# A two-block transformer kernel: key and query transposes of the attention stages moved into the linear panels ahead of them

## The chip, the cores and the metric

One NeuronCore of a Trainium2 chip runs the kernel. The metric is the device time of one execution in microseconds (us), lower is better. TensorE (PE) does the matrix products and the 128x128 transposes; VectorE (DVE), ScalarE (ACT) and GpSimd (POOL) work beside it; SyncE (SP), ACT and POOL issue the DMAs. PSUM has eight banks of 128 partitions by 512 floats, called bank 0 to bank 7 here.

## The reference, cut to what matters

Two blocks of two layers each work on 512 tokens of width 2048 in float32. Each layer is a normalisation, a wide input projection, several kinds of attention or gating on slices of it, and an output projection.

```
first block, 2 layers:  proj = rms_norm(x) @ w_in            # 512 x 5952
  A: 8 query heads on 2 key heads of 128, norm and rotation, softmax over all 512 keys
  B: 4 heads of 128+64, keys and queries from low-rank products cq @ w_uq, ckv @ w_ukv
  C: 4 heads of 128, softmax over a 2-D neighbourhood with a bias table
second block, 2 layers: proj = modulated rms_norm(x) @ w_in_2
  sliding window attention: 16 heads of 64 on 4 key heads, window 128, a sink per head
  spatial gating, gated linear attention in chunks of 64
each layer:             x + rms_norm(concat(gated outputs) @ w_out)
```

## The kernel before

**Order of the work.** Each engine has its instruction list written out by hand, and the lists meet only at counting semaphores. A projection is cut into panels of 512 output columns. In a panel, PE runs eight groups j = 0 to 7 (`panel`, L624); a group takes 256 of the 2048 input rows and is 24 products of 512 columns: for two k-tiles and four token tiles, high input by low weight, high by high, low by high (L644 to L646). All four token tiles accumulate in banks 0 to 3 (`LIN`). Ahead of group j PE waits at L631 for `lo_done`, which DVE raises once it has made the low half of that group's weights.

**How weights arrive.** SP loads a group's weights into `stage`, a ring of two (L480). ACT copies them rounded into `whi` (`split_hi`, L1032). DVE subtracts and writes `wlo` (`split_lo`, L1368); both rings hold four groups. SP may refill a slot of `stage` once DVE has made `wlo` from it. DVE's list for a panel (`panel`, L1386) is, for j = 2 to 7, the split of group j, then a hook `between(j)`, then, in panels that carry it, a pair of multiply-adds for the modulation vector of the second block (`mod_pair`, L1371, L1378 and L1383, on 512 KB blocks that POOL loads into a ring of two, L2174), and then the splits of groups 0 and 1 of the next panel with two more such pairs.

```
for j in range(LEAD, ND):
    split_lo(blk, l, p, j, width)
    ...
    if between:
        between(j)
    if mod is not None:
        mod_pair(l, mod, j - LEAD)
```

PE's own hook `between(j)` comes after the products of group j (L653).

**The end of a panel.** ACT and DVE empty the banks. Where the panel is a gate (panels 3, 8, 7 and 11 of the first block, 3 to 6 of the second), ACT takes tanh of each bank into one of two buffers `tanh_tmp` (L1082), and DVE multiplies it with the bank into Y (L1433); four such pairs run one after the other.

**The attention stages.** They stand between panels: C after panel 3, A after panel 8, B after panel 11, the sliding one (`swa`) after panel 6 of the second block. A stage opens with jobs (`job`, L671; `pair_job`, L807): PE transposes four 128x128 tiles of keys or queries into a bank, and DVE copies the bank to SBUF (`take_job`, L1494 and L1496; L1830, L1832). Jobs of the first block alternate between banks 0 and 1 (`JOB`), those of the sliding stage use bank 0 alone; both are linear banks, so PE waits until the gates are done (`banks_free`, L730). C has eight jobs ahead of its first score, A four, B seven of this kind (then products of the low-rank weights), the sliding one four. After them come units of 128 queries of a head: a score product (L689, banks 4 and 5), the row maximum on DVE (L1518, L1520), exp on ACT (L1153), four transposes of the probabilities (L698, banks 2 and 3), their copy (L1161), the value product (L707, banks 6 and 7), and the finish on DVE (L1537). In A and the sliding stage the query job of the next head is done at the head boundary.

**Which transposed queries lie where.** `qT_c`, `qT_a` and `qT_p` have four slots; slots 0 and 1 share their place with `tanh_tmp`. Head h lies in slot h modulo 4.

## Time and profile before

| | us |
|---|---|
| median of 3 runs | 3665.43 |
| lowest, highest run | 3655.36, 3665.99 |
| the profiled execution | 3658.3 |
| its span, first to last instruction | 3656.6 |
| mean granted TensorE clock | 0.978 |

In rows of the timeline the first number is the start in us from the start of the span, the second is the time covered, then engine, line of the kernel, operation, what is written and read, the shape and the count; brackets tell how long the engine sat idle before it and what ended that. PEclk is 1.00 where TensorE was granted its full 2.4 GHz and 0.50 where it was granted 1.2 GHz.

### The profile page before, as it was taken

What the parts mean: (1) busy time and instruction counts of PE and PEld (TensorE: products, weight loads), DVE (VectorE), ACT (ScalarE), POOL (GpSimd) and SP (SyncE); (2) the same over time, 40 slices, a digit from 0 to 9 for tenths busy, and PEclk for the clock granted to TensorE, in tenths of its full rate; (3) what the DMA queues carried; (4) which work ended last, traced back from release to release, by engine and by line L of the source; (5) the groups of instructions that cost most, each with busy time, mean ns of one, the idle gap of its engine ahead of it and who ended that gap; (6) DMA issues with size and microseconds to landing.
All of it is one profiled execution on the core that took longest, in us unless ns stands there. A gap on an engine that the chain in (4) does not pass through costs nothing.

```text
span 3656.6 us, 49927 instructions
## 1 busy us (share of the span) xinstructions
PE 3497.8 (96%) x17069; PEld 2807.3 (77%) x17069; DVE 1837.9 (50%) x3318; ACT 1128.3 (31%) x1810; POOL 152.2 (4%) x218
## 2 busy tenths in 40 slices
PE   7999999999999999999998999999997999999998
PEld 6878878678787887876876887787786888778786
DVE  5555765445665566554455324546625332625543
ACT  3232242142323223323324223432423222522431
POOL 1101001001110100000010000000000000000000
PEclk9999999999999999999998999999998999999999
DMA  7636316035663541330544332231333333032142
GB/s 269 210 96 194 114 30 205 29 116 184 211 216 121 169 149 58 119 115 24 187 148 140 98 95 60 61 104 35 139 103 108 100 95 97 19 95 92 53 150 98
DMA packets 183840, 430.28 MB, mean 118 GB/s; under 512 B 18166, under 2 KB 25777, under 8 KB 177240
## 3 DMA queue, kind: packets, MB, share of 16 engines
q1 hardware_dynamic: 151144, 298.11, 25.5%
q0 software_dynamic: 28992, 104.43, 9.3%
q10 hardware_dynamic: 3504, 25.22, 1.7%
q8 instruction: 108, 1.77, 0.2%
q14 instruction: 92, 0.75, 0.1%
HBM read 406.61 MB, written 24.75 MB: 118 GB/s over the span
## 4 chain that ended last, share of the span: by engine, by line
PE 88%; DVE 6%; DMA 2%; issue 2%; ACT 1%; DVEq 0%; ACTq 0%; SPq 0%; POOLq 0%
PE bank L644 23%; PE bank L646 23%; PE bank L645 23%; PE bank L689 4%; PE bank L707 3%; PE bank L681 2%; PE bank L698 2%; PE bank L668 1%; PE bank L844 1%; PE bank L822 1%; DMA wmod<-in_w_mod 1%; PE bank L833 1%; PE bank L677 1%; PE bank L898 1%; PE bank L885 1%
## 5 line engine op out<-in xcount | busy, mean ns | idle before, releaser
L644 PE MATMUL bank<-wlo,act_hi 128*128 128x512 f32 (+1 forms) x3968 | 1550.7, 391 | 7.8 <-DVE zone L1415 4.3
L646 PE MATMUL bank<-whi,act_lo 128*128 128x512 f32 (+1 forms) x3968 | 1537.4, 387 | 0.0
L645 PE MATMUL bank<-whi,act_hi 128*128 128x512 f32 (+1 forms) x3968 | 1536.3, 387 | 0.0
L1368 DVE TENSOR_TENSOR wlo<-stage,whi 128x1024 fp32r<-128x1024 f32 (+1 forms) x496 | 598.0, 1210 | 797.2 <-ACT whi L1032 795.4
L1032 ACT ACTIVATE whi<-stage 128x1024 fp32r<-128x1024 f32 (+1 forms) x496 | 514.9, 1048 | 1463.1 <-PE bank L646 796.6
L644 PEld LDWEIGHTS bank<-wlo,act_hi 128*128 128x128 f32 x3968 | 746.4, 188 | 179.5 <-issue 21.2
L646 PEld LDWEIGHTS bank<-whi,act_lo 128*128 128x128 f32 x3968 | 745.9, 188 | 152.4
L645 PEld LDWEIGHTS bank<-whi,act_hi 128*128 128x128 f32 x3968 | 746.6, 188 | 146.1
L1383 DVE SCALAR_TENSOR_TENSOR macc<-wmod,csil,macc 128x512 f32<-128x512 f32 x360 | 269.8, 749 | 108.5 <-DMA wmod<-in_w_mod 78.8
L2174 POOL DMA_DIRECT2D wmod<-in_w_mod x192 | 136.9, 713 | 1734.6 <-DVE macc L1383 1708.3
L707 PE MATMUL bank<-zone 128*128 128x128 f32 x1024 | 134.6, 275 | 0.0
L707 PEld LDWEIGHTS bank<-zone 128*128 128x128 f32 x1024 | 124.3, 192 | 0.0
L1161 ACT ACTIVATE zone<-bank 128x512 f32<-128x512 f32 x128 | 76.4, 597 | 123.7 <-PE bank L698 123.4
L1554 DVE TENSOR_TENSOR Y<-bank,zone 128x512 f32<-128x512 f32 (+1 forms) x64 | 43.2, 691 | 126.4 <-ACT mprod L1205 69.2
L689 PE MATMUL bank<-zone 128*128 128x512 f32 x192 | 98.8, 599 | 5.8 <-ACT zone L1153 3.9
L698 PEld LDWEIGHTS bank<-ident,zone 128*128 128x128 f32 x512 | 61.7, 141 | 53.5 <-issue 50.2
L1433 DVE SCALAR_TENSOR_TENSOR Y<-zone,bank 128x512 f32<-128x512 f32 (+1 forms) x64 | 43.5, 687 | 104.8 <-ACT zone L1082 102.8
L668 PE MATMUL bank<-ident,Y 128*128 128x128 f32 x384 | 59.4, 289 | 26.4 <-DMA Y<-in_x 15.1
L698 PE MATMUL bank<-ident,zone 128*128 128x128 f32 x512 | 78.8, 277 | 0.0
L668 PEld LDWEIGHTS bank<-ident,Y 128*128 128x128 f32 x384 | 49.2, 149 | 38.3 <-issue 21.3
L1471 DVE SCALAR_TENSOR_TENSOR act_lo<-bank,act_hi 128x512 fp32r<-128x512 f32 x64 | 41.8, 684 | 51.9 <-ACT act_hi L1110 51.9
L1181 ACT ACTIVATE zone<-bank,nmx 128x257 f32<-128x257 f32 (+1 forms) x128 | 56.1, 447 | 18.0 <-DVE nmx L1843 18.0
(231 smaller groups left out, 2448.4 us busy)
## 6 DMA issues: line engine op xcount, KB each, us to landing
stage<-in_w_in SPq DMA_DIRECT2D x352, 512.0 KB, 3.7
wmod<-in_w_mod POOLq DMA_DIRECT2D x192, 512.0 KB, 4.5
stage<-in_w_out SPq DMA_DIRECT2D x128, 512.0 KB, 4.1
out<-Y ACTq DMA_DIRECT2D x20, 1024.0 KB, 5.5
zone<-out SPq DMA_DIRECT2D x4, 4096.0 KB, 14.2
stage<-in_w_in SPq DMA_DIRECT2D x16, 320.0 KB, 3.6
Y<-in_x ACTq DMA_DIRECT2D x4, 1024.0 KB, 9.6
rpb_tiles<-rpb_pad POOLq DMA_DIRECT2D x16, 224.0 KB, 7.6
```

Source lines behind the costliest of these rows:

```text
L644: pe.matmul(out, hi_x, lo_w, start=(k == 0), stop=False)
L645: pe.matmul(out, hi_x, hi_w, start=False, stop=False)
L646: mm = pe.matmul(out, lo_x, hi_w, start=False, stop=(k == KC - 1))
L668: tr = pe.transpose(XP[k % 4][:, tok(t)], src[:, t, tok(k)], ident[:, :])
L689: mm = pe.matmul(SCORE[u % 2][:, 0:P * len(range(TT))], lhs, rhs, start=(r == 0), stop=(r == len(parts) - 1))
L698: mm = pe.transpose(TURN[u % 2][:, tok(kt)], probs[:, u % 4, tok(kt)], ident[:, :])
L707: mm = pe.matmul(OUTB[u % 2][:, 0:HD], probsT[:, u % 4, tok(n)], br["v"](i // 4, kt), start=(n == 0), stop=(n == len(tiles) - 1))
L1032: act.activation(whi[:, j % RH, :, 0:width], stage[:, j % RS, :, 0:width], ACT.Copy)\
L1161: act.activation(probsT[:, u % 4, 0:w], TURN[u % 2][:, 0:w], ACT.Copy).then_inc(pt_done.sem, 1)
L1368: dve.tensor_tensor(wlo[:, j % RH, :, 0:width], stage[:, j % RS, :, 0:width], whi[:, j % RH, :, 0:width].bitcast(F32), ALU.subtract).then_ ...
L1383: dve.scalar_tensor_tensor(out=macc[:, :], in0=wmod[:, i % 2, k % 2, :], scalar=csil[:, k:k + 1], in1=macc[:, :], op0=ALU.mult, op1=ALU.ad ...
L2174: pool.dma_start(wmod[:, i % 2, :, :], src.rearrange("o (a p) n -> p (o a) n", p=P))\
```

## The change

Jobs of four stages move into the panel ahead of the stage, into banks that the panel does not use, and the head-to-slot map is rotated by two, so that heads 0 and 1 lie in the slots that `tanh_tmp` does not cover.

- C (panel 3): PE does job k after group k + 1, for k = 0 to 5 (four keys, two queries), into banks 4 and 5; after the last of them it transposes the other two query heads into banks 6 and 5, which ACT copies out once the gates are done. DVE takes job 0 and job 1 at j = 2 and job j - 1 at j = 3 to 6. The wait for free linear banks comes after the second score.
- A (panel 8): PE does the two key jobs after group 5 and the first query job after group 6; DVE takes them at j = 6 and j = 7. Later query jobs stand after the second score of each head.
- B (panel 11): three of the four jobs on `cq_b` go behind group 6, into banks 4 to 6; ACT copies them out after the gates.
- Sliding (panel 6): PE does four jobs after groups 2 to 5 into banks 4 and 5; DVE takes them at j = 3 to 6. Later query jobs are done two heads ahead. The score and output banks are exchanged.

```diff
-        PAIR_SCORE, PAIR_TURN, PAIR_OUT, PAIR_JOB = [bank[2:4], bank[4:6]], bank[6], [bank[7], bank[1]], bank[0]
+        PAIR_SCORE, PAIR_TURN, PAIR_OUT, PAIR_JOB = [bank[4:6], bank[6:8]], bank[2], [bank[3], bank[1]], bank[0]
+        EARLY = bank[4:7]
+        LATE_C = [bank[6], bank[5]]
...
-            return [(qT_c[:, h, tok(t)], kT_c[:, h, :])]
+            return [(qT_c[:, (h + 2) % 4, tok(t)], kT_c[:, h, :])]
...
+        C_EARLY, A_EARLY, P_EARLY = C_H + 2, A_KV + 1, 4
+        def job_bank(n):
+            side = 1 <= n < 1 + C_EARLY + A_EARLY
+            return (SIDE if side else JOB)[n % 2]
...
             def attention(blk, l, br, turned=None, more=None, opened=None, second=None):
...
+                    if turned and i % 4 == 0 and i < n:
+                        turned(i // 4)
+                    if i == 1 and second:
+                        second()
                     if i < n:
                         score(blk, l, br, i)
+                    if i == 1 and opened:
+                        opened()
+                    if more and i % 4 == 1 and i < n:
+                        more(i // 4)
...
-                for n, jb in enumerate(JOBS_C):
-                    job(0, l, BR_C["j0"] + n, jb)
-                pe.wait_ge(job_ev.sem, job_ev.at(0, l, BR_C["j0"] + 8))
-                attention(0, l, BR_C)
+                def turns_c(j):
+                    if 1 <= j <= C_EARLY:
+                        job(0, l, j0 + j - 1, JOBS_C[j - 1])
+                    if j == C_EARLY:
+                        for h in range(2):
+                            if h == 1:
+                                pe.wait_ge(job_ev.sem, job_ev.at(0, l, j0 + C_EARLY - 1))
+                            apart(pe)
+                            for t in range(TT):
+                                mm = pe.transpose(LATE_C[h][:, tok(t)], JOBS_C[C_EARLY + h][1][t], ident[:, :])
+                            mm.then_inc(qc_turned.sem, 1)
+                panel(0, l, 3, row=2, between=turns_c)
+                def opened_c():
+                    banks_free(l, 4)
+                    pe.wait_ge(mod_ev.sem, mod_ev.at(0, l, 3))
+                def second_c():
+                    pe.wait_ge(qc_out.sem, qc_out.at(0, l, 2))
+                attention(0, l, BR_C, turned_c, None, opened_c, second_c)
...
+                def turns_a(j):
+                    if j == 5:
+                        pe.wait_ge(prep.sem, prep.at(0, l, A_READY + 1))
+                        job(0, l, i0, JOBS_AK[0])
+                        job(0, l, i0 + 1, JOBS_AK[1])
+                    if j == 6:
+                        job(0, l, i0 + 2, JOBS_AQ[0])
+                panel(0, l, 8, between=turns_a)
...
+                def turns_b(j):
+                    if j == 6:
+                        pe.wait_ge(prep.sem, prep.at(0, l, BTM_READY + 1))
+                        for r in range(3):
+                            apart(pe)
+                            for t in range(TT):
+                                mm = pe.transpose(EARLY[r][:, tok(t)], cq_b[:, t, tok(r)], ident[:, :])
+                            mm.then_inc(cq_turned.sem, 1)
+                panel(0, l, 11, row=8, between=turns_b)
...
             def swa(l):
+                    if i == 1:
+                        banks_free(l, 7, 1)
+                    if i % 4 == 2 and hp + 2 < S_H // 2:
+                        pair_job(l, J_QT + hp + 2)
...
+                def turns_p(j):
+                    if j == 2:
+                        pe.wait_ge(prep.sem, prep.at(1, l, S_READY + 1))
+                    if 2 <= j < 2 + P_EARLY:
+                        pair_job(l, J_KT + j - 2)
+                panel(1, l, 6, between=turns_p)
...
                 in_panel(l, 3, take_tanh(), row=2)
+                for t in (2, 3):
+                    act.wait_ge(lin_free[t].sem, lin_free[t].at(0, l, 4))
+                for h in range(2):
+                    _, _, _, dst, scale = JOBS_C[C_EARLY + h]
+                    act.wait_ge(qc_turned.sem, qc_turned.at(0, l, h + 1))
+                    act.activation(dst, LATE_C[h][:, :], ACT.Copy, scale=scale).then_inc(qc_out.sem, 1)
...
-                panel(0, l, 3, take_gate(lambda p: Y_C, lambda p: 0), mod=3)
-                for n, jb in enumerate(JOBS_C):
-                    take_job(0, l, BR_C["j0"] + n, jb)
+                def turned_c(j):
+                    if j == LEAD:
+                        take_job(0, l, j0, JOBS_C[0])
+                    if 0 <= j - 1 < C_EARLY:
+                        take_job(0, l, j0 + j - 1, JOBS_C[j - 1])
+                panel(0, l, 3, take_gate(lambda p: Y_C, lambda p: 0), between=turned_c, mod=3)
...
+                def turned_a(j):
+                    rotated_a(j)
+                    if j == 6:
+                        take_job(0, l, i0, JOBS_AK[0])
+                        take_job(0, l, i0 + 1, JOBS_AK[1])
+                    if j == 7:
+                        take_job(0, l, i0 + 2, JOBS_AQ[0])
+                panel(0, l, 8, take_gate(lambda p: PW, lambda p: 2), between=turned_a)
...
+                def turned_p(j):
+                    if 3 <= j < 3 + P_EARLY:
+                        pair_job(l, J_KT + j - 3)
+                panel(1, l, 6, take_gate(lambda p: (p - 3) * PW, lambda p: p - 3, 1), between=turned_p)
```

## Rows read from the trace of the kernel before

**Rows 1.** The page: part 1 (busy, share, instructions), part 4 (last chain by engine).

```profile
PE 3497.8 (96%) x17069; PEld 2807.3 (77%) x17069; DVE 1837.9 (50%) x3318; ACT 1128.3 (31%) x1810; POOL 152.2 (4%) x218
...
PE 88%; DVE 6%; DMA 2%; issue 2%; ACT 1%; DVEq 0%; ACTq 0%; SPq 0%; POOLq 0%
```

**Rows 2.** Timeline of VectorE in panel 3, layer 0: start, us, engine, line, operation.

```profile
164.82 1.23 DVE L1368 TENSOR_TENSOR wlo<-stage,whi 128x1024 fp32r<-128x1024 f32 x1 [0.30 <-ACT whi L1032]
...
171.56 1.22 DVE L1368 TENSOR_TENSOR wlo<-stage,whi 128x1024 fp32r<-128x1024 f32 x1
172.70 1.64 DVE L1383 SCALAR_TENSOR_TENSOR macc<-wmod,csil,macc 128x512 f32<-128x512 f32 x2
174.26 1.22 DVE L1368 TENSOR_TENSOR wlo<-stage,whi 128x1024 fp32r<-128x1024 f32 x1
176.94 1.65 DVE L1383 SCALAR_TENSOR_TENSOR macc<-wmod,csil,macc 128x512 f32<-128x512 f32 x2 [1.46 <-DMA wmod<-in_w_mod]
...
187.80 1.23 DVE L1368 TENSOR_TENSOR wlo<-stage,whi 128x1024 fp32r<-128x1024 f32 x1 [2.45 <-ACT whi L1032]
...
193.24 1.23 DVE L1368 TENSOR_TENSOR wlo<-stage,whi 128x1024 fp32r<-128x1024 f32 x1 [2.65 <-ACT whi L1032]
...
208.87 1.28 DVE L1433 SCALAR_TENSOR_TENSOR Y<-zone,bank 128x512 f32<-128x512 f32 x2 [0.35 <-ACT zone L1082]
```

**Rows 3.** Timeline of TensorE inside panel 0, transposes between linear products.

```profile
39.92 0.60 PE L668 MATMUL bank<-ident,Y 128*128 128x128 f32 x4
40.27 0.48 PE L644 MATMUL bank<-wlo,act_hi 128*128 128x512 f32 x1
...
43.12 0.60 PE L668 MATMUL bank<-ident,Y 128*128 128x128 f32 x4
```

**Rows 4.** Timeline at the opening of attention C, layer 0.

```profile
208.04 0.39 PE L646 MATMUL bank<-whi,act_lo 128*128 128x512 f32 x1
...
210.61 1.06 PE L677 MATMUL bank<-ident,zone 128*128 128x128 f32 x8 [2.18 <-DVE Y L1433]
211.27 1.29 DVE L1494 COPY zone<-bank 128x512 f32<-128x512 f32 x2 [1.12 <-PE bank L677]
...
219.31 0.69 ACT L1153 ACTIVATE zone<-bank,nmx 128x512 f32<-128x512 f32 x1 [9.89 <-DVE nmx L1518]
```

**Rows 5.** Timeline at the opening of attention A, layer 0.

```profile
475.68 2.87 DVE L1433 SCALAR_TENSOR_TENSOR Y<-zone,bank 128x512 f32<-128x512 f32 x4 [2.36 <-ACT zone L1082]
...
479.09 3.68 PE L677 MATMUL bank<-ident,zone 128*128 128x128 f32 x16 [2.13 <-DVE Y L1433]
...
484.09 0.69 DVE L1520 TENSOR_REDUCE nmx<-bank 128x1 f32<-128x512 f32 x1 [0.58 <-PE bank L689]
...
485.00 0.78 ACT L1153 ACTIVATE zone<-bank,nmx,rsq 128x512 f32<-128x512 f32 x1 [7.18 <-DVE nmx L1522]
```

**Rows 6.** Timeline of TensorE at the opening of attention B, layer 0.

```profile
679.50 1.12 PE L677 MATMUL bank<-ident,zone 128*128 128x128 f32 x8 [2.07 <-DVE Y L1433]
681.06 5.13 PE L677 MATMUL bank<-ident,zone 128*128 128x128 f32 x20 [0.44 <-DVE late L1496]
```

**Rows 7.** Timeline at the opening of the sliding attention, layer 0.

```profile
2253.60 2.21 DVE L1433 SCALAR_TENSOR_TENSOR Y<-zone,bank 128x512 f32 x3
...
2264.06 0.37 ACT L1181 ACTIVATE zone<-bank,nmx 128x129 f32<-128x129 f32 x1 [9.08 <-DVE nmx L1843]
```

**Rows 8.** Windows: length, each engine's busy time (instructions), granted TensorE clock, DMA.

```profile
208.50:217.20 8.70, 4.74 (x32) 3.37 (x32) 6.46 (x11) 0.92 (x2) 0.00 (x0) 1.00 0.00 1
479.00:482.40 3.40, 3.29 (x15) 2.81 (x16) 1.60 (x3) 0.00 (x0) 0.00 (x0) 0.50 0.00 0
680.40:690.60 10.20, 8.01 (x29) 6.02 (x28) 4.86 (x7) 0.60 (x1) 0.00 (x0) 0.50 0.01 2
1581.50:1584.90 3.40, 3.40 (x9) 2.66 (x8) 3.26 (x10) 0.63 (x1) 0.36 (x1) 0.50 1.01 377
```

More of the change, by code:

```diff
@@ L270, in build @@
         b_hi = count("b_hi", 1 + 3 * B_H, 0)
+        cq_turned = count("cq_turned", 3, 0)
+        cq_out = count("cq_out", 3, 0)
+        qc_turned = count("qc_turned", 2, 0)
+        qc_out = count("qc_out", 2, 0)
         score_done = count("score_done", UNITS, PAIRS)
@@ L400, in build @@
         JOBS_B1 = [turn_job([cq_b[:, t, tok(r)] for t in range(TT)], P, cqT[:, r, :], cols[:, B_QC + r:B_QC + r + 1])
-                   for r in range(4)] + \
+                   for r in range(3, 4)] + \
                   [turn_job([ckv_b[:, t, tok(r)] for t in range(TT)], P, ckvT[:, r, :], cols[:, B_KC + r:B_KC + r + 1])
@@ L848, in swa @@
             def swa(l):
-                for n in range(J_KT, J_QT + 1):
-                    pair_job(l, n)
                 for i in range(PAIRS + 3):
-                    if i % 4 == 0 and i < PAIRS:
-                        hp = i // 4
-                        if hp + 1 < S_H // 2:
-                            pair_job(l, J_QT + hp + 1)
+                    hp = i // 4
+                    if i == 0:
+                        pe.wait_ge(job_ev.sem, job_ev.at(1, l, J_KT + P_EARLY))
+                    elif i % 4 == 0 and i < PAIRS:
                         pe.wait_ge(job_ev.sem, job_ev.at(1, l, J_QT + hp + 1))
@@ L1235, in _ @@
                 in_panel(l, 11, take_tanh(), row=8)
+                act.wait_ge(lin_done.sem, lin_done.at(0, l, 12 * TT))
+                for r in range(3):
+                    act.wait_ge(cq_turned.sem, cq_turned.at(0, l, r + 1))
+                    act.activation(cqT[:, r, :], EARLY[r][:, :], ACT.Copy, scale=cols[:, B_QC + r:B_QC + r + 1])\
+                       .then_inc(cq_out.sem, 1)
                 job_high(l, B_KP, kpT_hi)
@@ L1489, in take_job @@
                 if kind == "turn":
-                    src = JOB[n % 2][0:width, 0:sum(s.shape[0] for s in parts)]
+                    src = job_bank(n)[0:width, 0:sum(s.shape[0] for s in parts)]
                 else:
-                    src = JOB[n % 2][:, 0:width]
+                    src = job_bank(n)[:, 0:width]
                 if isinstance(scale, float) and scale == 1.0:
@@ L1538, in finish, with attention @@
                                          op0=ALU.mult, op1=ALU.mult).then_inc(fin_done.sem, 1)
-            def attention(blk, l, br, early=None):
+            def attention(blk, l, br, more=None):
                 n = 4 * br["heads"]
                 for i in range(n + 3):
-                    if early and i % 4 == 0 and i < n:
-                        early(i // 4)
                     if i < n:
                         row_max(blk, l, br, i)
+                    if more and i % 4 == 1 and i < n:
+                        more(i // 4)
                     if i >= 3:
@@ L1732, in _, with more_a @@
                 panel(0, l, 7, take_gate(lambda p: 0, lambda p: 1), between=a_between1(l))
-                panel(0, l, 8, take_gate(lambda p: PW, lambda p: 2), between=a_between2(l))
-                j0 = BR_A["j0"]
-                for n, jb in enumerate(JOBS_AK + JOBS_AQ[0:1]):
-                    take_job(0, l, j0 + n, jb)
-                def next_queries(h):
+                i0 = BR_A["j0"]
+                rotated_a = a_between2(l)
+                def turned_a(j):
[5 more added lines that the diff above has]
+                        take_job(0, l, i0 + 2, JOBS_AQ[0])
+                def more_a(h):
                     if h + 1 < A_H:
-                        take_job(0, l, j0 + 3 + h, JOBS_AQ[h + 1])
-                attention(0, l, BR_A, next_queries)
+                        take_job(0, l, i0 + 3 + h, JOBS_AQ[h + 1])
+                panel(0, l, 8, take_gate(lambda p: PW, lambda p: 2), between=turned_a)
+                attention(0, l, BR_A, more_a)
                 panel(0, l, 9, take_copy(lambda t, p: cq_b[:, t, :]), next_width=B_CKV_W, mod=7)
@@ L1759, in rotated @@
                         dve.wait_ge(dve_link.sem, dve_link.now(0, l))
-                for jb in JOBS_B1[0:6]:
+                for jb in JOBS_B1[0:3]:
                     take_job(0, l, n, jb)
@@ L1862, in swa @@
             def swa(l):
-                for n in range(J_KT, J_QT + 1):
-                    pair_job(l, n)
                 for i in range(PAIRS + 3):
-                    if i % 4 == 0 and i // 4 + 1 < S_H // 2:
-                        pair_job(l, J_QT + i // 4 + 1)
                     if i < PAIRS:
                         pair_max(l, i)
+                    if i % 4 == 2 and i // 4 + 2 < S_H // 2:
+                        pair_job(l, J_QT + i // 4 + 2)
                     if i >= 3:
```

74 lines of the change are left out of this document (37 added, 37 removed).

## The prediction

> **What bounds the kernel now.** I read the page first: TensorE is busy 96% of the span and makes up 88% of the last chain, so time is lost or won only where PE waits [rows 1]. Then I read the four openings in the timeline. Each shows the same picture: PE stands while four gates run, then does short transposes in turn with DVE's copies, and exp, which starts the attention pipeline, comes late [rows 4 to 7]. The change aims at these. Last I read DVE's order inside panel 3, because the moved copies are put into it [rows 2]. The reader is to see there that DVE runs far ahead of PE: a group of PE lasts 5.44 us (spacing of the splits at 187.80 and 193.24), panel 3 ends at 208.43, so group 3 starts at about 181.2 and group 7 at 203.0, while their low weights were ready at 172.8 and 189.0 [rows 2, 4]. This lead of 8 to 14 us is why PE never waits inside the panel.
>
> **Price of a transposed job inside a panel.** Four transposes among linear products: from one such set to the next with 12 products between them 3.20 us, less 12 x 0.227 (5.44 / 24) = 2.73, so 0.47 us a job [rows 2, 3].
>
> **C, panel 3: a wait at every group.** PE does job j - 1 after group j, and DVE takes job j - 1 in its own hook of the same j, which stands behind the split of group j and ahead of the split of group j + 1. So for j = 2 to 6 DVE cannot start on the weights of group j + 1 before PE has finished group j, and PE cannot start group j + 1 without them. The lead is gone five times in a panel. Queued behind DVE's wait are the job's copy, a pair of multiply-adds and the split, and PE waits for all of it. From the first transpose to the start of the copy 0.66 us (210.61 to 211.27), the copy 0.60 to the next start [rows 4], the pair 1.56 (172.70 to 174.26), the split 1.22 [rows 2], and about 0.1 to hand over: 4.15. Without the wait PE would go on after 0.35 (39.92 to 40.27) [rows 3]. So 3.8 us of wait for each of five groups is 19.0, and six jobs at 0.47 are 2.8; the two further query sets behind group 6 lie inside the last wait and cost nothing, or 0.9 if that wait is absent. Sum 21.8 a layer, 43.6 in two. The queues passed: the loads of SP and POOL have over 9 us a group here and are not late; each load of `stage` waits for a split two groups back.
>
> **The clock in these waits.** No row shows a 3.8 us wait between linear groups. The nearest rows are idle times of about 2.1 us: at A's opening the clock was 0.50 right after it for 3.4 us, at B's for 10.2 us, at C's it stayed 1.00 after 2.18 us [rows 4 to 6, 8]. In a linear panel at 0.50 only 9 products start in 3.4 us instead of 15 [rows 8], so 3.4 us at the lower level lose at most 1.7. A wait can lose nothing (as at C's opening) up to 5.1 (10.2 us at the lower level). I take 2.0 a wait, a little over one 3.4 us stretch, since the wait is nearly twice as long as those that lowered it: ten waits, 20 us, with bounds 0 and 51.
> The Trainium skill ("TensorE: Matmul & The Clock Gate", section "HAM oscillation — how this bites in real kernels") says that groups of matmuls separated by waits of this sort find the clock lowered again at each group. By that rule all ten waits pay, as I count; by C's opening row none does, and the sum would be 20 us less.
>
> **C, the opening.** Before, exp starts 10.9 us after the last product (208.43 to 219.31) [rows 4]. After, DVE is late: when group 7 starts at T, it still has three pairs and two splits to do. A pair's data is there 5.3 us after the pair two before it was done (171.64 to 176.94, with a wait for the DMA) [rows 2]; that puts the last two pairs at T + 4.0 and T + 6.9, and the gates at T + 8.6, where now they begin before PE's last product. Gates 2.9 [rows 5], then two ACT copies of 0.6, and exp starts at T + 12.9, which is 7.5 after PE's end at T + 5.4. Gain 3.4, less 0.6 because the second score now waits for those copies: 2.8. PE stands over 5 us there, so I charge one 3.4 us stretch at 0.50, 1.7. Net 1.1 a layer, -2.2 in two (bounds +4 and -6).
>
> **A.** Gates end at 478.55, exp starts at 485.00: 6.45 us [rows 5]. After, both scores stand ready and only a row maximum and its scaling remain, 0.91 (484.09 to 485.00) and 0.1: 5.4 saved. Three jobs in the panel cost 1.4, and the next head's job, formerly in the opening, 0.4. Net 3.6, -7.2 in two. Here DVE takes the keys after group 5 but the split that follows is for group 7, a whole group later: 0.9 + 1.3 + 1.2 = 3.4 after group 5 against 5.9, so PE is not held; if that cover were gone it would cost what exceeds 5.9. The lower clock of 479.00 to 482.40 [rows 8] lies within the 6.45 and may go. At later head boundaries the four transposes cost what they cost now: nothing.
>
> **B.** Five jobs took 5.13 us, 1.0 each [rows 6]. Three leave the opening, -3.0, and cost 1.4 in panel 11; the three ACT copies lie beside DVE's four. Net 1.6, -3.2 in two (bounds 0 and -4).
>
> **Sliding.** Gates end at 2255.81, exp starts at 2264.06: 8.25 us [rows 7]. After: the sinks' sign and a maximum, 0.9, taken from A. Four jobs in panel 6 cost 1.9. Net 5.4, -10.8 in two. Here DVE takes job k one hook later than PE turns it, so the split of the next group is only delayed to about 2.6 us into a 5.4 us group, and no wait arises. Exchanged score banks let the first two scores run before the gates are done; in the loop PE has the same jobs, two heads ahead instead of one, and I price that at nothing, since PE is the bound there either way.
>
> **Sum.** +43.6 + 20 - 2.2 - 7.2 - 3.2 - 10.8 = +40.2 on the profiled execution of 3658.3, that is 3698.5. The median of the runs lies 7.1 higher, which would give 3705.6. I forecast 3702.
>
> **The rivals.** First, *waits without the clock*: the five waits come, but the clock stays at 1.00. For it speaks the opening of C with 2.18 us idle and PEclk 1.00 [rows 4, 8]; against it A and B. Sum: +43.6 - 5.6 - 7.2 - 3.2 - 10.8 = +17, that is 3675 to 3682.
> Second, *a deeper clock loss*: the lower level holds through most of a group, as for 10.2 us at B, about 4 us a wait. +60, that is 3718 to 3726.
> Third, and on the other side, *the lead covers the take*: DVE's block in panel 3 is not what PE waits for. Its place is the first product of groups 3 to 7. Then C's panel costs only eight jobs, 3.8, and its opening, counted from the gates' end (208.87 + 1.28 = 210.15) to exp (219.31) [rows 2, 4], gains 9.2 less 1.3 for the two ACT copies and 0.6 for the second score, 7.3; net 3.5 a layer. With the other stages that is 7.0 + 21.2 = 28 less than now, 3630 on the profiled time, 3637 on the median. It decides from the wait's length: all gains together, against the jobs in C, are about 21 us, so ten waits of less than 2.1 us each would make the kernel faster. Against it stands the order of DVE's list: the split of group j + 1 is behind the take of job j - 1, and 1.56 + 1.22 of that chain alone are over 2.1. That the change does not do what it says in A, B or the sliding stage (a score that still waits for a bank) would add up to 21 us to the forecast.
>
> **How the numbers follow.** Forecast with the clock loss of 1 to 3 us a wait: 0.60. Waits without the clock: 0.20. Deeper loss: 0.10. The lead covers the take: 0.10. The range takes in the first two and half of the third: from 3674 (no clock loss, own time) to 3728 (about 4 us a wait on the median, some gain missed). A measurement of this kernel can tell about 0.3%, 11 us, from no change: slower means above 3676.4, faster below 3654.4. The forecast and the deeper case lie above; of the second most lies above, a quarter within. So slower 0.84, same 0.06, faster 0.10.
>
> **What the changed profile would show.** Five idle times of PE in each panel 3, some 3.8 us, ended by DVE's split, at the first product of groups 3 to 7; panel 3 longer by 20 to 35 us; PEclk 0.50 after most of them. DVE's split of group j + 1 would start right behind a copy and a pair. The gates of C would begin after PE's last product, not before it. At A and the sliding stage exp about 1 us behind the last gate; at B four jobs instead of seven. No idle time in panels 8, 11 and 6. I would be wrong if panel 3 had no idle PE, or if panels 8 or 6 had some.

## The result and the profile after

The kernel after the change takes 3688.64 us (median of five runs, 3682.19 to 3696.83) against 3658.65 (3655.36 to 3665.99) for the kernel before: ratio 1.0076 with a 95% interval of 1.0055 to 1.0098, 30 us longer. The profiled execution of after took 3696.83, the longest of its five; its span is 3695.1 and its mean granted clock 0.972, against 0.978. In the rows of after, the products of a panel are L661 to L663, DVE's split L1448, its pairs L1458 and L1463, the take of a job L1574 or L1576, a job's transposes L694, the two late query sets of C L789, the score L706 and exp L1222.

From the page of after, parts 1 and 5 (columns of part 5: busy us and mean ns, then idle time before the group and who ended most of it), to be laid beside [rows 1]:

```profile
PE 3513.6 (95%) x17069; PEld 2822.6 (76%) x17069; DVE 1828.3 (49%) x3308; ACT 1131.9 (31%) x1820; POOL 151.8 (4%) x218
...
L661 PE MATMUL bank<-wlo,act_hi 128*128 128x512 f32 (+1 forms) x3968 | 1561.5, 394 | 40.9 <-DVE wlo L1448 33.5
```

PE has the same number of instructions, is busy 15.8 us longer, and now waits 33.5 us for `wlo`. Where these are, a view of the waits of TensorE shows, cut to 165 to 245 us, which is panel 3 of layer 0 (total, times, longest):

```profile
PE bank L661 <- DVE wlo L1448: 16.2, 5, 3.5
```

Five waits in one panel, as many in the other layer. The first of them, in the timelines of TensorE and VectorE:

```profile
181.29 0.39 PE L663 MATMUL bank<-whi,act_lo 128*128 128x512 f32 x1
181.52 0.60 PE L694 MATMUL bank<-ident,zone 128*128 128x128 f32 x4
185.33 0.80 PE L661 MATMUL bank<-wlo,act_hi 128*128 128x512 f32 x1 [3.21 <-DVE wlo L1448]
185.93 0.63 PE L662 MATMUL bank<-whi,act_hi 128*128 128x512 f32 x1
```

```profile
182.16 0.69 DVE L1574 COPY zone<-bank 128x512 f32<-128x512 f32 x1 [5.24 <-PE bank L694]
182.77 0.48 DVE L1458 TENSOR_SCALAR macc<-wmod,csil 128x512 f32<-128x512 f32 x1
183.39 0.75 DVE L1463 SCALAR_TENSOR_TENSOR macc<-wmod,csil,macc 128x512 f32<-128x512 f32 x1
184.06 1.22 DVE L1448 TENSOR_TENSOR wlo<-stage,whi 128x1024 fp32r<-128x1024 f32 x1
```

DVE stands 5.24 us until PE has done the job's transposes, then does copy, pair and split in a row, and PE starts 0.05 us after the split. DVE's lead of 8 to 14 us is gone. The next products are longer, 0.63 for 0.39. Windows of after tell why (length, busy time of PE, PEld, DVE, ACT and POOL with the instructions, granted clock, DMA share, GB/s). The first is the whole panel, the next two are stretches behind waits, and the fourth is the rest of panel 3 with the start of the opening. The last four are the ways through the stage of B (two) and the sliding attention (two); a way is the time from a panel's last product to the next panel's first.

```profile
164.60:239.00 74.40, 58.16 (x224) 44.99 (x223) 21.89 (x27) 7.31 (x9) 4.27 (x6) 0.86 0.27 87
...
184.20:191.00 6.80, 5.67 (x13) 4.51 (x14) 1.08 (x1) 0.28 (x1) 0.71 (x1) 0.50 0.51 157
197.90:201.30 3.40, 3.40 (x9) 2.63 (x9) 0.00 (x0) 0.00 (x0) 0.02 (x1) 0.50 0.76 223
...
225.20:242.20 17.00, 11.42 (x54) 8.71 (x52) 10.24 (x13) 3.86 (x5) 2.13 (x3) 1.00 0.51 168
...
704.20:801.93 97.73, 90.71 (x423) 59.42 (x421) 46.27 (x110) 33.05 (x70) 0.00 (x0) 0.97 0.00 1
1674.17:1769.14 94.97, 87.87 (x423) 57.78 (x421) 46.24 (x110) 33.05 (x70) 0.00 (x0) 1.00 0.01 2
2295.82:2363.02 67.20, 63.47 (x491) 51.41 (x489) 55.09 (x267) 47.61 (x164) 0.00 (x0) 0.97 0.02 7
3150.43:3230.06 79.63, 75.88 (x491) 61.40 (x489) 55.93 (x267) 47.72 (x164) 0.00 (x0) 0.81 0.02 6
```

The same four ways in the kernel before:

```profile
677.04:777.21 100.17, 93.13 (x434) 61.67 (x433) 48.47 (x113) 31.32 (x67) 0.00 (x0) 0.95 0.01 2
1626.46:1730.05 103.59, 96.74 (x435) 63.49 (x433) 48.57 (x113) 31.32 (x67) 0.00 (x0) 0.92 0.01 2
2253.79:2329.83 76.04, 69.28 (x506) 54.55 (x505) 58.88 (x271) 48.67 (x164) 0.00 (x0) 0.91 0.01 1
3115.76:3190.74 74.98, 68.21 (x506) 53.82 (x505) 58.64 (x271) 48.68 (x164) 0.00 (x0) 0.93 0.01 1
```

The openings of C and A in after (timeline rows of ACT and DVE). In C the gates begin at 241.81, after PE's last product (237.98); exp follows two copies. In A the last gate ends at 508.29 (505.42 and 2.87) and exp starts at 509.12, 0.83 behind it, with a maximum and its scaling between:

```profile
241.81 0.68 DVE L1513 SCALAR_TENSOR_TENSOR Y<-zone,bank 128x512 f32<-128x512 f32 x1
...
244.77 1.09 ACT L1300 ACTIVATE zone<-bank 128x512 f32<-128x512 f32 x2 [0.89 <-DVE Y L1513]
245.74 0.69 ACT L1222 ACTIVATE zone<-bank,nmx 128x512 f32<-128x512 f32 x1
```

```profile
505.42 2.87 DVE L1513 SCALAR_TENSOR_TENSOR Y<-zone,bank 128x512 f32<-128x512 f32 x4 [1.20 <-ACT zone L1151]
508.21 0.68 DVE L1600 TENSOR_REDUCE nmx<-bank 128x1 f32<-128x512 f32 x1
...
509.12 0.78 ACT L1222 ACTIVATE zone<-bank,nmx,rsq 128x512 f32<-128x512 f32 x1 [1.55 <-DVE nmx L1602]
```

A table of the starts of PE's products gives the whole account: a panel is timed from the start of its first product to that of its last, a way from there to the next panel's first. Both profiled executions, in us, layer 0 and layer 1; the net is of both layers, from unrounded times:

| | panel before | panel after | way before | way after | net | forecast |
|---|---|---|---|---|---|---|
| C | 44.5, 44.5 | 74.5, 76.0 | 45.5, 45.5 | 43.9, 42.6 | +57.0 | +61.4 |
| A | 44.1, 44.1 | 45.5, 45.5 | 80.4, 80.3 | 74.8, 74.8 | -8.4 | -7.2 |
| B | 46.7, 48.3 | 49.8, 48.1 | 100.2, 103.6 | 97.7, 95.0 | -8.2 | -3.2 |
| sliding | 43.3, 43.3 | 45.3, 45.3 | 76.0, 75.0 | 67.2, 79.6 | -0.3 | -10.8 |

Together +40.1; the rest of the kernel gives 1.6 back, and 3696.83 less 3658.3 is 38.5. The medians are only 30.0 apart, as the profiled execution of after is the longest of its five.

Panel 6 has no idle time of PE. Panel 8 has one, of 0.52 us, but the kernel before has it too; first before, then after (layer 0):

```profile
460.35 0.50 PE L644 MATMUL bank<-wlo,act_hi 128*128 128x512 f32 x1 [0.51 <-DVE wlo L1368]
```

```profile
488.70 0.50 PE L661 MATMUL bank<-wlo,act_hi 128*128 128x512 f32 x1 [0.52 <-DVE wlo L1448]
```

Panel 11 has one as well, 1.96 and 1.83 us in after, 1.84 and 1.82 us before. The change made none of them.

### The profile page after: what moved, and what is told of

Read it like the earlier page. It is cut to its first block, busy times and chain, and to the rows that moved or that the text cites. A ratio compares the mean times of both kernels' runs of the same rounds, so it can differ in the third digit from the quotient of the medians.

```text
span 3695.1 us, 49917 instructions
## 1 busy us (share of the span) xinstructions
PE 3513.6 (95%) x17069; PEld 2822.6 (76%) x17069; DVE 1828.3 (49%) x3308; ACT 1131.9 (31%) x1820; POOL 151.8 (4%) x218
## 4 chain that ended last, share of the span: by engine, by line
PE 87%; DVE 7%; DMA 3%; issue 2%; ACT 1%; DVEq 0%; ACTq 0%; SPq 0%; POOLq 0%
PE bank L661 23%; PE bank L663 22%; PE bank L662 22%; PE bank L706 4%; PE bank L724 3%; PE bank L698 2%; PE bank L715 2%; PE bank L906 1%; PE bank L685 1%; PE bank L884 1%; DVE wlo L1448 1%; PE bank L895 1%; DMA wmod<-in_w_mod 1%; DVE macc L1463 1%; PE bank L962 1%
## 5 line engine op out<-in xcount | busy, mean ns | idle before, releaser
L661 PE MATMUL bank<-wlo,act_hi 128*128 128x512 f32 (+1 forms) x3968 | 1561.5, 394 | 40.9 <-DVE wlo L1448 33.5
L663 PE MATMUL bank<-whi,act_lo 128*128 128x512 f32 (+1 forms) x3968 | 1544.5, 389 | 0.0
L1448 DVE TENSOR_TENSOR wlo<-stage,whi 128x1024 fp32r<-128x1024 f32 (+1 forms) x496 | 597.8, 1210 | 727.0 <-ACT whi L1101 725.2
L661 PEld LDWEIGHTS bank<-wlo,act_hi 128*128 128x128 f32 x3968 | 751.1, 189 | 214.9 <-DVE wlo L1448 37.6
L663 PEld LDWEIGHTS bank<-whi,act_lo 128*128 128x128 f32 x3968 | 750.5, 189 | 155.1
L1463 DVE SCALAR_TENSOR_TENSOR macc<-wmod,csil,macc 128x512 f32<-128x512 f32 x360 | 270.0, 750 | 107.4 <-DMA wmod<-in_w_mod 78.0
L706 PE MATMUL bank<-zone 128*128 128x512 f32 x192 | 101.4, 615 | 13.0 <-ACT zone L1300 11.6
L715 PEld LDWEIGHTS bank<-ident,zone 128*128 128x128 f32 x512 | 61.5, 142 | 47.8 <-issue 47.6
L1513 DVE SCALAR_TENSOR_TENSOR Y<-zone,bank 128x512 f32<-128x512 f32 (+1 forms) x64 | 43.3, 687 | 81.5 <-ACT zone L1151 79.6
L685 PEld LDWEIGHTS bank<-ident,Y 128*128 128x128 f32 x384 | 48.8, 148 | 37.8 <-issue 21.8
L1574 DVE COPY zone<-bank 128x512 f32<-128x512 f32 x36 | 24.6, 688 | 89.5 <-PE bank L694 82.6
```

The lines of the kernel that those rows point to most:

```text
L661: pe.matmul(out, hi_x, lo_w, start=(k == 0), stop=False)
L663: mm = pe.matmul(out, lo_x, hi_w, start=False, stop=(k == KC - 1))
L685: tr = pe.transpose(XP[k % 4][:, tok(t)], src[:, t, tok(k)], ident[:, :])
L706: mm = pe.matmul(SCORE[u % 2][:, 0:P * len(range(TT))], lhs, rhs, start=(r == 0), stop=(r == len(parts) - 1))
L715: mm = pe.transpose(TURN[u % 2][:, tok(kt)], probs[:, u % 4, tok(kt)], ident[:, :])
L1448: dve.tensor_tensor(wlo[:, j % RH, :, 0:width], stage[:, j % RS, :, 0:width], whi[:, j % RH, :, 0:width].bitcast(F32), ALU.subtract).then_ ...
```

## The experiments

Each edit is to the kernel after unless it says otherwise, each was timed in five rounds against the kernel before on the same chip, and ratios are to that. Panels and ways are timed as in the table.

**DVE takes C's jobs one hook later.** The theory puts the loss on DVE taking job j - 1 in the hook of the same j in which PE does it.

```diff
-                    if j == LEAD:
-                        take_job(0, l, j0, JOBS_C[0])
-                    if 0 <= j - 1 < C_EARLY:
-                        take_job(0, l, j0 + j - 1, JOBS_C[j - 1])
+                    if 0 <= j - 2 < C_EARLY:
+                        take_job(0, l, j0 + j - 2, JOBS_C[j - 2])
```

> The changed kernel, with DVE taking C's job j - 2 instead of j - 1 in its hook of j (j = 2 to 7). Theory (the take holds the next group's weights): no idle PE at groups 3 to 7 of panel 3; the panel falls from 74.5 and 76.0 us to about 48.2 (44.5 + 8 jobs at 0.47), and the way from its last product to the next panel from 43.9 to about 38, since the gates are on time. About 3625 to 3635 us, 55 to 65 below the changed kernel and 1% below the one before. Rival (the loss comes from the transposes and banks, not from who waits for whom): no more than 10 us below the changed kernel, about 3680.

Measured: 3636.39 (3629.41 to 3647.86), ratio 0.9946 [0.9927, 0.9964]: faster than before. Groups of TensorE between 165 and 245 us:

```profile
L661 PE MATMUL bank<-wlo,act_hi 128*128 128x512 f32 x62 | 24.8, 401 | 0.0
```

The idle time is 0.0 where it was 16.2, and panel 3 lasts 48.2 us in both layers. The median is 1 us above the expected range. C's way is 43.5 and 43.7, not the 38 expected. The timeline of DVE says why: the last job is taken behind group 6, the last of DVE's pairs waits for its DMA, and the gates still begin after PE's last product (211.61).

```profile
205.69 0.69 DVE L1576 TENSOR_SCALAR zone<-bank 128x512 f32<-128x512 f32 x1 [2.54 <-PE bank L694]
...
213.28 1.65 DVE L1463 SCALAR_TENSOR_TENSOR macc<-wmod,csil,macc 128x512 f32<-128x512 f32 x2 [1.52 <-DMA wmod<-in_w_mod]
214.85 1.28 DVE L1513 SCALAR_TENSOR_TENSOR Y<-zone,bank 128x512 f32<-128x512 f32 x2
```

**C put back.** Panel 3, the eight jobs and C's head-to-slot map stand as in the kernel before; A, B and the sliding stage stay changed.

```diff
...
+                with pe.Fori(1, 4) as p:
+                    panel(0, l, p, row=p - 1)
+                banks_free(l, 4)
+                pe.wait_ge(mod_ev.sem, mod_ev.at(0, l, 3))
+                for n, jb in enumerate(JOBS_C):
+                    job(0, l, BR_C["j0"] + n, jb)
...
```

> The changed kernel with stage C alone put back as it was (eight jobs behind panel 3, banks 0 and 1). Theory: faster than before by the gains of A (2 x 4.1), B (about 2 x 2) and the sliding stage (2 x 6.8 if the clock holds there): 3633 to 3650 us. Rival (part of the loss comes from the sliding stage at the lower clock, as seen in its second layer in the changed kernel's trace): 3655 us or more.

Measured: 3639.99 (3632.57 to 3652.00), ratio 0.9950 [0.9932, 0.9967]. C reads 44.5 and 45.5, 44.5 and 46.4; A 45.5 and 74.8 twice. So the three other stages make the kernel some 18 us faster, and C's part costs 49 of the median (3688.64 less 3639.99), or 46 by the ratios (1.0076 less 0.9950).

**The wait alone.** The kernel before, with no job moved; DVE only waits where the change makes it wait.

```diff
+                def held(j):
+                    if 2 <= j <= 6:
+                        dve.wait_ge(w_used.sem, w_used.at(0, l, 3 * (ND - 1) + j + 1))
-                panel(0, l, 3, take_gate(lambda p: Y_C, lambda p: 0), mod=3)
+                panel(0, l, 3, take_gate(lambda p: Y_C, lambda p: 0), between=held, mod=3)
```

> The kernel before, with one thing added: in panel 3, in its hook of j = 2 to 6, DVE waits until PE has finished group j. No job is moved. Theory: five idle times of about 3.1 us (hand-over 0.2, pair 1.56, split 1.22, hand-over 0.1) in each panel 3, each followed by a stretch at 0.50; panel 3 longer by 15.5 for the waits and 8 to 12 for the clock: +45 to +55 us on the kernel before, about 3710 less what the earlier end of other work gives back. Rival (DVE's lead is not needed): within 5 us of the kernel before.

Measured: 3716.00 (3713.78 to 3722.26), ratio 1.0162 [1.0148, 1.0175]. TensorE's groups between 165 and 245 us, and the timeline of the first wait (PE, then DVE):

```profile
L644 PE MATMUL bank<-wlo,act_hi 128*128 128x512 f32 x61 | 28.0, 458 | 14.8 <-DVE wlo L1368 14.8
```

```profile
183.40 0.80 PE L644 MATMUL bank<-wlo,act_hi 128*128 128x512 f32 x1 [2.75 <-DVE wlo L1368]
```

```profile
180.82 0.49 DVE L1378 TENSOR_SCALAR macc<-wmod,csil 128x512 f32<-128x512 f32 x1 [15.37 <-PE bank L646]
```

That is 59 us over the kernel before by the ratio, for the 45 to 55 expected. A semaphore wait with no work of its own lengthens the panel from 44.5 to 67.9 and 67.2, and C's way by 4, since the gates come late. In this trace DVE stood idle 15.37 us at the first of these waits: engine time was not short there, and yet PE had to wait for what stands behind the wait in DVE's list. The waits are 2.75 to 3.02 long, 0.46 less than with the change, where transposes and copy lie in the chain too.

**The waits filled.** PE does products of 512 columns into bank 6, whose result nobody reads, in each of the five waits.

```diff
                         job(0, l, j0 + j - 1, JOBS_C[j - 1])
+                    if 2 <= j <= C_EARLY:
+                        for _ in range(14 if j < C_EARLY else 9):
+                            pe.matmul(bank[6][:, :], act_hi[:, 0, tok(0)], act_hi[:, 1, :], start=True, stop=True)
```

> The changed kernel, with PE kept busy in the five waits of panel 3: 14 (9 behind group 6) products of 512 columns into bank 6 that nobody reads. The waits themselves stay. Theory (about a third of the panel's 30 us is the lower clock after the waits): granted clock 1.00 through panel 3, the panel 64 to 66 us instead of 74.5 and 76.0, the kernel 18 to 24 us below the changed one, 3665 to 3671. Rival (all of it is the waits): no change within 4 us, 3685 to 3692; and if the products outlast the waits, slower.

Measured: 3677.90 (3667.16 to 3681.69), ratio 1.0046 [1.0032, 1.0061]. TensorE's groups between 165 and 245 us:

```profile
L661 PE MATMUL bank<-wlo,act_hi 128*128 128x512 f32 x61 | 24.5, 402 | 1.3 <-DVE wlo L1451 1.3
...
L785 PE MATMUL bank<-act_hi 128*128 128x512 f32 x65 | 16.2, 398 | 0.0
```

DVE is as late as before, but no stretch of panel 3 is at 0.50 any more, and the panel lasts 65.8 in both layers. So of the 30 us the lower clock was 8.7 (layer 0) and 10.1 (layer 1), and the waits with the jobs 21.3. The median is 7 us above the end of what was expected: it fell by 10.7, the profiled executions differ by 15.1 (3696.83 and 3681.69), and the panels by 18.8. The profiles show where most of the difference went: C's ways are 1.9 longer together, and B's ways, at a lower clock, are 99.0 and 100.0 instead of 97.7 and 95.0, 6.3 longer together. B's panels and the other ways are 2.1 shorter, and 2.4 is not accounted for. The sliding way of layer 1 is 79.6 with 30.7 us at 0.50, as in after.

**The pair ahead of the take.** In panel 3 DVE does its pair of multiply-adds before it waits for the job, so that only copy and split are behind the wait (`pair_first` is set for that panel alone).

```diff
+                    if pair_first:
+                        mod_pair(l, mod, j - LEAD)
                     if between:
                         between(j)
-                    if mod is not None:
+                    if mod is not None and not pair_first:
                         mod_pair(l, mod, j - LEAD)
```

> The changed kernel, with DVE's pair of multiply-adds in panel 3 moved ahead of its take, so that it is done while PE works on the group; PE's order and the take itself stay. Theory (the wait is the sum of copy, pair and split behind PE's transposes): each of the waits falls by the pair's 1.56 us, from 3.5 to about 1.9 us, the panel by 8 us for the waits and by up to 10 for the clock, and the pairs are no longer late for the gates, so the opening gains some 3 us: 20 to 40 us below the changed kernel, 3650 to 3668. Rival (the wait's length is set by something else than this chain): waits stay at 3.5 us.

Measured: 3667.78 (3659.96 to 3676.19), ratio 1.0028 [1.0018, 1.0038]. The idle time in the panel:

```profile
L661 PE MATMUL bank<-wlo,act_hi 128*128 128x512 f32 x61 | 26.0, 427 | 8.7 <-DVE wlo L1448 8.7
```

Four waits of 1.91 and one of 1.04 in each layer: 3.47 less 1.56, the length of the pair, to the hundredth. So the pair was a link of the chain. The panels last 61.5 and 63.2; five of the ten waits were followed by 3.4 us at 0.50. C's way (44.2, 44.1) did not gain the 3 us expected.

**PE does each job one group earlier.** DVE's list stays as it is; job 0 follows group 0.

```diff
-                    if 1 <= j <= C_EARLY:
-                        job(0, l, j0 + j - 1, JOBS_C[j - 1])
+                    if 0 <= j < C_EARLY:
+                        job(0, l, j0 + j, JOBS_C[j])
```

> The changed kernel, with PE doing C's job j after group j (j = 0 to 5) instead of job j - 1; DVE's list is as in the changed kernel. Theory: DVE's take of job j - 1 in its hook of j is now a whole group behind PE, so no wait at groups 3 to 7, panel 3 at 48.2 us as with the take one hook later; and as the last take lies one group earlier, the last pairs and then the gates come about 3.5 us earlier, so C's way to the next panel falls from 43.5 to about 40. 3626 to 3633 us, some 7 below that version. Rival (the late gates there came from something else): no better than that version, 3636.

Measured: 3636.61 (3631.34 to 3646.14), ratio 0.9942 [0.9927, 0.9958]. Panel 48.2 twice, C's way 40.9 and 41.3: some 2.5 us better than with the later take, for the 3.5 expected from earlier gates. The median is the same as there and 4 us above the expected range: the runs of one kernel lie 15 us apart, and the 5 us that two layers gain in C cannot be seen in that. DVE now works one group ahead of PE:

```profile
194.53 0.69 DVE L1576 TENSOR_SCALAR zone<-bank 128x512 f32<-128x512 f32 x1 [2.55 <-PE bank L694]
195.13 1.64 DVE L1463 SCALAR_TENSOR_TENSOR macc<-wmod,csil,macc 128x512 f32<-128x512 f32 x2
196.69 1.22 DVE L1448 TENSOR_TENSOR wlo<-stage,whi 128x1024 fp32r<-128x1024 f32 x1
200.44 0.69 DVE L1576 TENSOR_SCALAR zone<-bank 128x512 f32<-128x512 f32 x1 [2.54 <-PE bank L694]
```

The same order as in after, copy, pair, split, but the split at 196.69 is for a group that PE starts only after the transposes that precede 200.44; DVE stands idle 2.5 us for each take, and nobody waits for it.

**The gap of the sliding stage filled.** With the jobs one group earlier, PE does eight products of 512 columns into bank 6, which nobody reads, between the first and the second score.

```diff
+                    if i == 1:
+                        for _ in range(8):
+                            pe.matmul(bank[6][:, :], act_hi[:, 0, tok(0)], act_hi[:, 1, :], start=True, stop=True)
                     if i < PAIRS:
                         pair_score(l, i)
```

> As the version with PE one group earlier, and in the sliding stage PE does 8 products of 512 columns into bank 6, that nobody reads, between the first and the second score, where it would stand idle for 2.26 us waiting for the gates and the first exp. Theory (that idle time is what lets the clock fall, for 3.4 us in some executions and for 30.7 in others): granted clock 1.00 through the sliding stage in both layers, its way to the next panel 67.5 to 68.5 us in both instead of 67.2 to 79.6, and the median 3 to 8 us below the version without the fill. Rival (the lower clock there comes from the stage's own small products): stretches at 0.50 as before and a loss of 1 us a layer.

Measured: 3628.09 (3626.84 to 3633.20), ratio 0.9920 [0.9907, 0.9932]. First PE's first two scores and its gap in after (layer 0, then the gap of layer 1), then the same place in this kernel (timelines), and its two ways (windows):

```profile
2296.13 0.93 PE L884 MATMUL bank<-zone 64*128 64x128 f32 x8
2299.31 0.70 PE L884 MATMUL bank<-zone 64*128 64x256 f32 x4 [2.25 <-ACT zone L1250]
...
3153.94 1.23 PE L884 MATMUL bank<-zone 64*128 64x256 f32 x4 [2.26 <-ACT zone L1250]
```

```profile
2237.89 2.11 PE L919 MATMUL bank<-act_hi 128*128 128x512 f32 x8
2239.93 1.41 PE L884 MATMUL bank<-zone 64*128 64x256 f32 x8
```

```profile
2237.15:2303.24 66.09, 64.23 (x499) 51.89 (x497) 55.02 (x267) 47.40 (x164) 0.00 (x0) 1.00 0.01 4
3092.22:3158.31 66.09, 64.24 (x498) 51.91 (x497) 54.99 (x267) 47.40 (x164) 0.00 (x0) 1.00 0.02 6
```

A score of this stage is four products in the rows, so in after the gap stands behind the first two scores, done back to back, and the third waits for the first exp (`ACT zone L1250`). The expectation has the gap one score too early; the eight products stand one score ahead of it and fill it all the same. Both ways last 66.1 us at a clock of 1.00, where after had 67.2 and 79.6, and the runs lie 6 us apart instead of 15. The trace of the version without the fill has 67.4 and 67.3, with 3.4 us at 0.50 in each, so against that one the fill gains 1.2 a layer. The median fell by 8.5, a little more than expected, and the intervals of the two ratios overlap slightly.

**The sliding stage as before.** With the jobs one group earlier, the sliding stage alone is put back, banks and slots too.

```diff
-        PAIR_SCORE, PAIR_TURN, PAIR_OUT, PAIR_JOB = [bank[4:6], bank[6:8]], bank[2], [bank[3], bank[1]], bank[0]
+        PAIR_SCORE, PAIR_TURN, PAIR_OUT, PAIR_JOB = [bank[2:4], bank[4:6]], bank[6], [bank[7], bank[1]], bank[0]
...
-                panel(1, l, 6, between=turns_p)
+                banks_free(l, 7, 1)
```

> As the version with PE one group earlier, with the sliding stage alone put back as it was before the change. Theory: panel 6 at 43.3 and the stage at 75 to 76 us in both layers instead of 45.3 and 67.2 to 79.6; so it is slower than the version with the new stage by 13 us where the clock holds there, and faster by up to 2 us a layer where it does not: on the median 5 to 12 us slower. Rival (the lower clock eats the gain): same within 3 us.

Measured: 3644.15 (3634.20 to 3647.71), ratio 0.9952 [0.9937, 0.9967]; panels and ways 43.3 and 75.1, 43.4 and 76.1. The median is 7.5 above that of the version with the new stage, inside the expected 5 to 12, but the two ratios are only 0.10% or 4 us apart and their intervals overlap: the runs do not rule out the rival. The traces show a gain: panels and ways of the stage sum to 237.9 here and to 225.1 there, where only 3.4 us a layer were at 0.50.

**C's gap filled too.** To the kernel with the filled sliding gap, 14 products into bank 7 ahead of C's second score, unread as well.

```diff
                 def second_c():
+                    pe.wait_ge(mod_ev.sem, mod_ev.at(0, l, 3))
+                    for _ in range(14):
+                        pe.matmul(bank[7][:, :], act_hi[:, 0, tok(0)], act_hi[:, 1, :], start=True, stop=True)
                     pe.wait_ge(qc_out.sem, qc_out.at(0, l, 2))
```

> As the version with the sliding gap filled, and in C's opening PE also does 14 products of 512 columns into bank 7 between the first score and the second, where it stands idle for 3.77 us. Theory (an idle time of PE of 2 to 6 us brings the lower clock, and only that): no stretch at 0.50 at C's opening, C's way to the next panel about 40 us in both layers instead of 42.3 and 41.1, the median 2 to 5 us lower, 3623 to 3626. Rival (the products delay the second score by as much as the clock gives back): same within 2 us.

Measured: 3627.02 (3617.64 to 3637.80), ratio 0.9907 [0.9883, 0.9930]. C's way is 40.2 in both layers and nothing at C is at 0.50, but the median cannot be told from the kernel before this one.

**B's gap filled too.** Eight products into bank 7 behind panel 11, ahead of the wait for the gates, unread too.

```diff
+                pe.wait_ge(mod_ev.sem, mod_ev.at(0, l, 9))
+                for _ in range(8):
+                    pe.matmul(bank[7][:, :], act_hi[:, 6, tok(0)], act_hi[:, 7, :], start=True, stop=True)
                 banks_free(l, NIN)
-                pe.wait_ge(mod_ev.sem, mod_ev.at(0, l, 9))
```

> As the version with the gaps of the sliding stage and of C filled, and behind panel 11 PE does 8 products of 512 columns into bank 7 before it waits for the gates. Theory: the 1.9 us idle time there is filled, B's way to the next panel becomes 95 us in both layers instead of 95 to 100, the median 2 to 6 us lower again. Rival (B's clock falls by the later waits for DVE and ACT in its jobs): stretches at 0.50 stay in B, no change.

Measured: 3630.00 (3628.09 to 3633.52), ratio 0.9910 [0.9891, 0.9928]: no gain. The windows of B's two ways, in this kernel and then in the one with only C and the sliding gap filled:

```profile
674.78:774.22 99.44, 94.22 (x431) 62.09 (x429) 46.26 (x110) 33.03 (x70) 0.00 (x0) 0.95 0.01 2
1618.65:1716.46 97.81, 92.57 (x430) 60.88 (x429) 46.21 (x110) 33.02 (x70) 0.00 (x0) 0.97 0.01 2
```

```profile
674.26:769.28 95.02, 87.96 (x422) 57.77 (x421) 46.24 (x110) 33.04 (x70) 0.00 (x0) 1.00 0.01 2
1613.17:1708.17 95.00, 87.95 (x422) 57.76 (x421) 46.23 (x110) 33.05 (x70) 0.00 (x0) 1.00 0.01 2
```

With the filler the clock still fell, without it both layers kept 1.00. The idle time that was filled is gone (1.91 us became 0.11), but the stretches at 0.50 in this kernel begin later: at 682.2, behind a wait of 1.84 us, and at 723.1 and 1665.2, at waits of 0.44 and 1.42 us for DVE in the products of the low-rank weights.

```profile
681.77 2.51 PE L698 MATMUL bank<-zone,late 128*128 128x256 f32 x6 [1.84 <-DVE act_hi L1591]
```

That is the place that the rival named. The same waits stand in the kernel without this filler (1.84 and 1.42 us), where the clock stayed at 1.00, so what decides in B was not found.

## Why the prediction was right, and where it was not

**The sign and its cause were right.** 3688.64 lies in the range, 13 us under the forecast of 3702. Against the profiled executions the sum of +40.2 met 38.5, but on the medians the change is +30.0, and the sum is 10 too high. Part of the 13 is the 7.1 by which the median before was taken to lie above the profiled execution: it came from three runs, and with five the median is 3658.65. That the waits come from the take in the same hook is shown both ways: adding only the wait makes the kernel before 59 us longer (3716.00 against 3656.8, by the ratio), and one group of distance, made on either engine, removes all idle time of the panel. The idle time in panel 8 stands in the kernel before too, so it is no sign against the prediction.

**The price of a wait.** Forecast 3.8 and 19.0 for five. The sum was made from start to start: at the fourth wait 217.28 to 221.35 is 4.07, less 0.35, so 3.7; the first is 181.52 to 185.33, 3.81 less 0.35, so 3.5, as its pair took only 1.29. The profile's idle time, 3.48, is the same wait less the 0.60 shown for the transposes. Waits and jobs were forecast at 21.8 a layer; with the clock held up they measured 21.3.

**The clock in the waits.** Forecast 2.0 a wait, 10 a layer; measured 8.7 and 10.1. Stretches at 0.50 followed nine of the ten waits, by turns 3.4 and 6.8 us long; at a pace of 9.51 us (5.44 for the group, 4.07 for transposes and wait) the groups of layer 0 came 11.26 apart over a short stretch and 12.34 and 12.42 over a long one, so they cost 1.75 and 2.8 to 2.9. The rule named in the forecast ("TensorE: Matmul & The Clock Gate", section "HAM oscillation — how this bites in real kernels" of the Trainium skill), a lowered clock at each group behind such a wait, agrees with this trace but for the last wait of layer 0, where the 17 us behind it read 1.00. That this wait was the shortest, 2.60, explains nothing, as the equal one of layer 1 was followed by 3.4 us at 0.50.

**C's opening.** Exp comes 7.5 after PE's end was the forecast; 245.74 less 238.2 (the last product's start, and 0.23) is 7.5. One stretch at 0.50 came too, of 6.8 us for the 3.4 charged. The way gained 1.6 and 2.9 for the 1.1 forecast.

**A.** 5.6 and 5.5 less in the way and 1.4 more in the panel, net 4.2 and 4.1 for 3.6; no new wait in panel 8. The way before had 3.4 us at 0.50, the way after none, which was counted as part of the opening.

**B was mis-sized.** The panel cost 1.4 (46.7 to 48.1, both at 1.00). The way depends on the clock first: in the traces with B changed it lasted 95.0 at a clock of 1.00, 97.6 to 98.1 at 0.97, 99.0 to 99.4 at 0.95 and 99.8 to 100.0 at 0.93; in the two with B as before, 100.2 at 0.95, 102.8 at 0.93 and 103.6 to 103.8 at 0.92. At equal clock the opening gained 0.7 to 3.0, where 3.0 was forecast, so that less the panel's 1.4 a layer is between 0.7 worse and 1.6 better, where 1.6 was forecast. The 8.2 us that after shows in B are therefore mostly a difference of clock, which the change may or may not have caused: the other kernels with B changed show its ways at anything from 0.93 to 1.00.

**The sliding stage failed in one step.** "Gates to exp" was right: exp starts 0.83 behind the last gate (2297.61 to 2298.44) for the 0.9 forecast, with 8.8 us less in the way of layer 0, 2.0 more in the panel. Not all of the 8.8 is the opening: the way before had 13.7 us at 0.50, this one 3.4. The step that failed was to price nothing for the clock there. A new idle time of 2.25 us stands between the second score and the third, since the third waits for the first exp, and that for the gates; in layer 1 it was followed by 30.7 us at 0.50, the way lasted 12.4 longer than in layer 0, and the 6.9 gained in layer 0 were lost again. With the gap filled both layers last 66.1. How large this miss is differs from execution to execution: in the six traces that have the new stage without the fill, layer 0 was at 0.50 for 3.4 us each time, layer 1 for 3.4, 13.7 or 30.7 us (two traces each), and its way lasted 67.3, 71.9 or 79.6. In this one the miss of 10.5 happened to be offset by B (5.0), C (4.4), A (1.2) and the 1.6 of the rest, so that the near hit of the sum is partly luck.

**The rivals.** Waits without the clock would have been 3675 to 3682: filling them gave 3677.9, so that rival priced the waits themselves rightly and left out the clock. That the median fell inside its range may be partly luck, as B's ways were 6.3 longer in that trace. The lead that covers the take fell at once. Its point of decision, waits of less than 2.1, was near the mark: with waits of 1.9 instead of 3.5 us the kernel came to 0.28% or 10 us above the kernel before. Five stretches of 3.4 us at 0.50 behind those waits, at 1.75 each, are 8.8 us of this, an estimate from the spacing of the groups above.

**The best version** is the kernel with PE's jobs one group earlier and the sliding gap filled, 3628.09 (0.9920) or, with C's filled as well, 3627.02 (0.9907): 0.8 to 0.9% below the kernel before. The idea of the change was sound; one index of one hook made it a loss.

## What to carry to other kernels

When work is handed from one engine to another inside a loop in which the second also feeds the first, put the take at least one round behind the making: in the same round the follower has to wait for the leader, the leader then for the follower, and every round pays the whole chain (here 3.5 us in each 5.44 us group, in addition to it). Look at the lead in the timeline before you put a wait into a feeding engine's list; its idle time (DVE 50% busy here) says nothing about whether it may wait. Before the clock is charged or credited to a change, compare stages at equal granted clock, and try whether products that nobody reads keep it up in a gap that cannot be removed.

## What was not expected of the hardware

The same instructions after the same idle time did not get the same clock: 2.25 us of idle at the opening of the sliding stage were followed by 3.4 us at 0.50 in layer 0 and 2.26 us by 30.7 us in layer 1, though PE was busy for 30.56 of them. Layer 0 had 3.4 us in all six traces of this stage, layer 1 had 3.4, 13.7 or 30.7. In windows of after:

```profile
2300.50:2303.90 3.40, 3.40 (x16) 2.30 (x14) 2.17 (x9) 1.94 (x7) 0.00 (x0) 0.50 0.02 5
3153.80:3184.50 30.70, 30.56 (x132) 24.41 (x132) 15.82 (x72) 13.09 (x49) 0.00 (x0) 0.50 0.00 1
```

What ended the long stretch is open. Eight unread products, 2.1 us of PE, in the gap removed both; nine and fourteen in C's waits did the same; eight ahead of B's gates removed the idle time there, but the clock fell later in the stage. Much of the 15 us by which runs of one kernel differ may come from such stretches: it was 6 us in the kernel with the sliding gap filled and 5 in the one with B's filled, but 20 with C's filled as well, so this stays a guess.
